# An eight-core trunk step divided at 1056 instead of 1184 columns, with tiles of 352 and 512

## The edit

The columns are divided into 1056 and 1024. The feed-forward tiles are three of 352 and two of 512 columns; the mixers take the 32 columns of the running streams and four tiles of 512, where they had 128, 512, 512, 512, 384 (HGRN2) and 384, 384, 384, 448, 448 (convolution). The input projection of HGRN2 is loaded for four groups of tiles, not five. The ring H has 22 places of 512 columns for 24 of 448, and the scratch arena is laid out for 1024 columns. The order of gate and up products that opened `ffn(0)` (two tiles first, for two row blocks, then the third) now opens `ffn(3)` too. The modes of the norms and the ranks of the order are other ones.

```diff
--- before.py
+++ after.py
@@ -32,19 +32,20 @@
 
 
 
-FT = tiles_of(0, [400, 392, 392, 448, 448])
-HT = tiles_of(0, [NS, 128, 512, 512, 512, 384])
-CT = tiles_of(0, [NS, 384, 384, 384, 448, 448])
+FT = tiles_of(0, [352, 352, 352, 512, 512])
+HT = tiles_of(0, [NS, 512, 512, 512, 512])
+CT = tiles_of(0, [NS, 512, 512, 512, 512])
 FA, FB = [0, 1, 2], [3, 4]
-HA, HB_ = [[0, 1], [2], [3]], [[4], [5]]
-
-CP = [[1, 2, 3], [4, 5]]
+HA, HB_ = [[0, 1], [2]], [[3], [4]]
+
+CP = [[1, 2], [3, 4]]
 WIDE = [sum(CT[i][1] for i in x) for x in CP]
-HW, NHB = 448, 24
+HW, NHB = 512, 22
 PT = 0.3
 NARROW = 6
-UNIT = [4.0, 0.6, 0.3, 4.8, 0.5, 0.1, 0.8, 1.1]
-HEAD = {'pe': -0.5, 'act': -0.7, 'dve': 0.0}
+LEAD = [0, 3]
+UNIT = [10.1, 0.4, 0.3, 5.0, 0.5, 0.3, 1.0, 0.4]
+HEAD = {'pe': 0.2, 'act': -0.2, 'dve': 0.0}
 assert all(sum(n for _, n in x) == T for x in (FT, HT, CT))
 
 LNG, LNB, LBO, NGO, BAO, BGO, WDWO, BDWO, CLGO, CLBO, B2O, NV = 0, 48, 96, 120, 121, 129, 137, 385, 393, 401, 409, 417
@@ -57,8 +58,9 @@
 LNI = {1: 0, 2: 1, 3: 2, 4: 3, 5: 4, 6: 5}
 
 
-MODE = {1: ('pqxe', 'px'), 2: ('pqxe', 'pq'), 3: ('pxe', 'pe'), 4: ('pxe', 'pqe'), 5: ('pq', 'px'), 6: ('px', 'pqe'), 7: ('p', 'e')}
-HALF = {1: 3, 2: 4, 3: 3, 4: 3, 5: 4, 6: 3, 7: 4}
+MODE = {1: ('pxe', 'pq'), 2: ('pqx', 'pqx'), 3: ('pxe', 'pqe'), 4: ('pqxe', 'pxe'), 5: ('pqx', 'pe'), 6: ('pxe', 'pqe'), 7: ('p', 'e')}
+HALF = {1: 3, 2: 3, 3: 3, 4: 3, 5: 3, 6: 3, 7: 3}
+LAST = len(HT) - 1
 
 
 def mode_of(s, i):
@@ -379,16 +381,17 @@
             if not first:
                 for ch in range(4 * g, 4 * g + 4):
                     load_dn(ch)
-            if first:
-
-                for f in tiles[:2]:
-                    unit(0, f)
-                for f in tiles[:2]:
-                    unit(1, f)
-                unit(0, tiles[2])
-                unit(1, tiles[2])
-                load_dn(0, [state["unit"]])
-            for j in js[2 if first else 0:6]:
+            lead = g == 0 and p in LEAD
+            if lead:
+
+                for j in (0, 1):
+                    for f in tiles[:-1]:
+                        unit(j, f)
+                unit(0, tiles[-1])
+                unit(1, tiles[-1])
+                if first:
+                    load_dn(0, [state["unit"]])
+            for j in js[2 if lead else 0:6]:
                 for f in tiles:
                     unit(j, f)
                 if first and 0 < j <= 4:
@@ -588,11 +591,11 @@
     chain = [("s0",)] * 8
     hgrn(HA, 0, chain, [first_in])
     ffn(2)
-    hgrn(HB_, 3, chain)
+    hgrn(HB_, len(HA), chain)
     st("sp", ("stp",), 0.2, chain, byt=524288)
     ffn(3)
     ffn(4)
-    st("dve", ("flip",), 0.2, [("ob", 5, h) for h in range(8)] + [("oadd", 5, d) for d in range(8)] + [("stp",)])
+    st("dve", ("flip",), 0.2, [("ob", LAST, h) for h in range(8)] + [("oadd", LAST, d) for d in range(8)] + [("stp",)])
     st("dve", ("hz",), dve_us(240), [("flip",)])
     st("sp", ("ldcc",), 0.2, [("flip",)], byt=245760)
     conv(0)
@@ -670,7 +673,7 @@
         ones = sb("ones", [128, 128], BF16)
         ident = sb("ident_sb", [128, 128], BF16)
         fz = sb("fz", [128, 2], F32)
-        ARENA_F = 14860
+        ARENA_F = 14528
         arena = sb("arena", [128, ARENA_F], F32)
         PS = [es.enter_context(nc.psum_tensor(f"ps{i}", [128, 512], F32)) for i in range(8)]
 
@@ -694,12 +697,12 @@
         SSB = [af(o0 + 14848 + 1024 * i, 256).rearrange("p (s v) -> p s v", v=128) for i in range(2)]
         WS = [ab(o0 + 16896 + 8192 * i, 4096) for i in range(2)]
         Y = af(0, 8 * WIDE[0]).rearrange("p (c t) -> p c t", t=WIDE[0])
-        UAT = [36864, 41592]
+        UAT = [32768, 36984]
         UBB = [af(b, 30 + WIDE[0]) for b in UAT]
-        halo = af(46320, 240).rearrange("p (c t) -> p c t", t=30)
-        U_s = af(47280, 8 * 2 * 46).rearrange("p (c s t) -> p c s t", s=2, t=46)
-        Y_s = af(50224, 256).rearrange("p (c t) -> p c t", t=32)
-        WCB = [ab(51248 + 4096 * i, 2048) for i in range(2)]
+        halo = af(41200, 240).rearrange("p (c t) -> p c t", t=30)
+        U_s = af(42160, 8 * 2 * 46).rearrange("p (c s t) -> p c s t", s=2, t=46)
+        Y_s = af(45104, 256).rearrange("p (c t) -> p c t", t=32)
+        WCB = [ab(46128 + 4096 * i, 2048) for i in range(2)]
         UWB = [ab(b, 2048) for b in UAT]
 
         vc = lambda col: vecs[:, col:col + 1]
@@ -1511,10 +1514,10 @@
             def flip():
 
                 for h in range(8):
-                    w8.wait_ge(*done("ob", 5, h))
+                    w8.wait_ge(*done("ob", LAST, h))
                     w8.wait_ge(*done("stss", h))
                 for d in range(8):
-                    w8.wait_ge(*done("oproj", 5, d))
+                    w8.wait_ge(*done("oproj", LAST, d))
                     w8.wait_ge(*done("oproj", 0, d))
                 w8.wait_ge(*done("stp"))
                 dve.memset(fz[:, 0:1], 0.0).then_inc(sem["flip"], 1)
@@ -1691,7 +1694,7 @@
 
             def stp():
                 for h in range(8):
-                    w8.wait_ge(*done("st", 5, h, 2))
+                    w8.wait_ge(*done("st", LAST, h, chunks(HT[LAST][1])[0] - 1))
                 sp.dma_start(out=so_p, in_=S_p[:]).then_inc(sem["stp"], 16)
 
             def ldcc():
```

## The computation

```python
def swiglu(x, w_gate, w_up, w_down):
    return (jax.nn.silu(x @ w_gate) * (x @ w_up)) @ w_down
...
def conv_mixer(x, cache, w_pw1, b_pw1, w_dw, b_dw, ln_g, ln_b, w_pw2, b_pw2):
    a, gate = jnp.split(x @ w_pw1 + b_pw1, 2, axis=-1)
    u = a * jax.nn.sigmoid(gate)
    u_ext = jnp.concatenate([cache.astype(u.dtype), u], axis=1)
    y = lax.conv_general_dilated(u_ext, w_dw[:, None, :].astype(u.dtype), window_strides=(1,), padding='VALID', ...) + b_dw
    y = jax.nn.silu(layer_norm(y, ln_g, ln_b))
    return y @ w_pw2 + b_pw2, u_ext[:, -(CONV_W - 1):]

def trunk(x, hgrn_state, conv_cache, w):          # D_MODEL 1024, D_FF 4096, N_HEADS 8, DEPTH 2
    for i in range(DEPTH):
        x = layer_norm(ALPHA * x + 0.5 * swiglu(x, ...[i, 0]), ...)
        m = hgrn2_mixer(x, ...) if i % 2 == 0 else conv_mixer(x, ...)
        x = layer_norm(ALPHA * x + m, ...)
        x = layer_norm(ALPHA * x + 0.5 * swiglu(x, ...[i, 1]), ...)
```

## The kernel as it stood

| | before |
|---|---|
| median of 3 runs | 3453.68 us (3451.83 to 3455.54) |
| profiled execution: time, span of the slowest core | 3453.6 us, 3452.1 us |
| TensorE busy (share of the span) | 3337.2 us (97%) |
| VectorE busy | 2155.0 us (62%) |
| ScalarE busy | 1378.5 us (40%) |
| DMA, HBM read | 543.17 MB |
| TensorE's first matmul starts | 14.68 us |
| TensorE's wait for GU weights, in all | 11.1 us in 5 waits |

### Its profile

One profiled execution on the slowest core, in us unless ns is written; L12 is line 12 of the kernel. 1 busy time (PEld: TensorE's weight loads), 2 busy tenths in 40 slices (PEclk: granted clock), 3 DMA queues, 4 the chain that ended last, 5 costly groups with the idle time before them and its releaser, 6 DMA issues.

```text
span 3452.1 us, 62198 instructions; the slowest of 8 cores (3432.8 to 3452.1 us)
## 1 busy us (share of the span) xinstructions
PE 3337.2 (97%) x20492; PEld 1867.3 (54%) x20492; DVE 2155.0 (62%) x3439; ACT 1378.5 (40%) x2340; POOL 247.1 (7%) x464
## 2 busy tenths in 40 slices
PE   7999999999999999989999999989999999999998
PEld 4555555555555565555555555545555555554444
DVE  3233655566676554262224899999865899996225
ACT  2111577767676663151112521252563321354113
POOL 0000000000000000000000000000000000000010
PEclk9999999999999999999999999999999999999999
DMA  7445467656543745423343554644344244425443
GB/s 143 71 87 91 74 117 133 103 98 112 102 83 65 126 81 100 74 50 59 55 71 62 86 86 80 83 74 75 67 86 81 49 80 80 69 38 124 86 82 90
DMA packets 91589, 291.13 MB, mean 84 GB/s; under 512 B 12560, under 2 KB 33552, under 8 KB 84880
## 3 DMA queue, kind: packets, MB, share of 16 engines
q0 software_dynamic: 73408, 266.53, 46.3%
q1 hardware_dynamic: 17872, 20.63, 2.0%
HBM read 543.17 MB, written 10.46 MB: 160 GB/s over the span
## 4 chain that ended last, share of the span: by engine, by line
PE 83%; DVE 5%; issue 5%; DMA 3%; ACT 3%; DVEq 0%; ACTq 0%; SPq 0%; POOL 0%; POOLq 0%
PE ps L822 79%; DMA GU<-wgu 2%; PE ps L904 1%; DMA arena<-win 1%; DVE xres L1355 1%; PE ps L874 1%; PE ps L859 1%; DVE xres L1317 1%; DMA xres<-x 1%; DVE xres L1349 1%; DVE xbf L1362 0%; DVE arena L1473 0%; ACT xbf L1076 0%; DVE arena L1554 0%; ACT xres L1084 0%
## 5 line engine op out<-in xcount | busy, mean ns | idle before, releaser
L822 PE MATMUL ps<-xbf,GU 128*128 128x392 bf16 (+2 forms) x10240 | 1852.6, 341 | 51.4 <-ACT xbf L1015 19.2
L822 PEld LDWEIGHTS ps<-xbf,GU 128*128 128x128 bf16 x10240 | 1000.3, 98 | 849.1 <-issue 75.7
L822 PE MATMUL ps<-H,DN 128*128 128x392 bf16 (+2 forms) x5120 | 930.0, 339 | 4.3 <-DVE H L1307 2.6
L1022 ACT ACTIVATE SG<-ps 128x392 f32<-128x392 f32 (+2 forms) x640 | 329.7, 517 | 1467.2 <-PE ps L822 1372.2
L1307 DVE TENSOR_TENSOR H<-SG,ps 128x392 bf16<-128x392 f32 (+2 forms) x640 | 373.6, 585 | 680.2 <-PE ps L822 643.8
L822 PEld LDWEIGHTS ps<-H,DN 128*128 128x128 bf16 x5120 | 497.2, 98 | 400.4 <-issue 11.2
L1554 DVE SCALAR_TENSOR_TENSOR arena<-arena,vecs_sb 128x1152 f32<-128x1152 f32 (+4 forms) x600 | 620.9, 1064 | 8.4 <-ACT arena L1232 3.6
L1317 DVE SCALAR_TENSOR_TENSOR xres<-ps,xres 128x448 f32<-128x448 f32 (+2 forms) x640 | 374.4, 587 | 299.5 <-PE ps L822 296.4
L822 PE MATMUL ps<-xbf,arena 128*128 128x384 bf16 (+4 forms) x2304 | 367.7, 311 | 10.0 <-issue 2.6
L1582 POOL DMA_DIRECT2D GU<-wgu x256 | 135.9, 531 | 2142.0 <-PE ps L822 2031.2
L822 PEld LDWEIGHTS ps<-xbf,arena 128*128 128x128 bf16 x2304 | 188.6, 97 | 163.5 <-issue 18.9
(11 more groups left out here) (119 smaller groups left out, 1752.7 us busy)
## 6 DMA issues: line engine op xcount, KB each, us to landing
GU<-wgu POOLq DMA_DIRECT2D x256, 512.0 KB, 6.3
DN<-wdn POOLq DMA_DIRECT2D x128, 512.0 KB, 10.9
arena<-win POOLq DMA_DIRECT2D x40, 1024.0 KB, 10.2
arena<-wp POOLq DMA_DIRECT2D x24, 512.0 KB, 6.1
arena<-wout POOLq DMA_DIRECT2D x10, 1024.0 KB, 9.7
xres<-x SPq DMA_DIRECT2D x4, 896.0 KB, 13.7
y<-xres SPq DMA_DIRECT2D x8, 448.0 KB, 2.6
xres<-x SPq DMA_DIRECT2D x4, 784.0 KB, 18.9
```

The source lines that it names most:

```text
L822: ins = pe.matmul(out, left(k), right(k), start=k == 0, stop=k == 7)
L1022: act.activation(sg_at(p, j, f), bank("gate", p, j, f)[:, :n], AF.Silu).then_inc(sem["silu"], 1)
```

## On the chip

The kernel now needs 0.77% more time.

The changed kernel is slower by a small but clear amount: the ratio to the kernel before is 1.0077, 95% interval 1.0063 to 1.0091, which is 3480 us against 3453.6. The plain median of its executions, 3511.92 us, holds some that were disturbed on the chip; the undisturbed ones lie at 3478.35 to 3479.72 us and only they are compared. The profiled execution spans 3476.7 us on its slowest core, 24.6 us more than the 3452.1 of before.

What follows compares the result with a forecast made beforehand. TensorE, busy 3337 of 3452 us, was taken as the bound, so time is its work plus idle time: 3453.7 + 35 - 6 - 7 - 5 - 1 + 1.5 = 3471 us, range 3435 to 3500.

Steps and rivals of the forecast that it cites:

- main step: Convolution of the second part beside the first part's feed-forward: VectorE becomes the longer engine, giving 35 us of new TensorE idle time.
- the sum behind the 35 us: Second convolution's stage: VectorE 27 us more, TensorE's filler 40 us less, its convolution 10 more; VectorE longer by some 50 us.
- Size of the imbalance: Second convolution's stage: VectorE the longer by some 50 us where both engines were equal.
- the share that is absorbed: End of the second convolution's stage: part of the 50 us, the filler's norm, about 20 us, can slide behind it.
- Price of a tap: Second part's convolution on VectorE: 1.04 ns a column; 180 taps gain 133 ns and 120 gain 67 ns, 32 us.
- TensorE's own work: Whole kernel: columns stay 2080, one mixer tile fewer takes away 256 HGRN2 and 192 convolution matmuls, about 6 us off.
- Waits for gate and up weights: Feed-forward of the second part: wider tiles cover 7 of 11 us of these waits.
- Start: Beginning of the kernel: the start comes 1 us sooner.
- Opening order of `ffn(3)`: Where the feed-forward starts after the first part's norm: the leading order saves some 5 us.
- Last norm: End of the kernel: a longer last norm adds 1.5 us.
- way to the other side: Second part reaches its convolution earlier, HGRN2 stages (about 40 us TensorE idle) close up: 3435 us; faster had chance 0.25.

## Afterwards

### Why the prediction was right

It forecast 3471 us (3435 to 3500) and slower as the likeliest outcome; the kernel takes 3480, 0.77% more. Its main step, that the stage of the second convolution loses its balance, was right, with idle time there up by 33.7 us for 35 forecast. But the sum behind the 35 us had its sizes wrong, and the whole came near partly because two things that it left out nearly cancelled.

The main cause. The columns are worked on in two parts, and one part's mixer runs beside the other part's feed-forward. In the stage where the convolution of the second part runs beside the feed-forward pass of the first part (`ffn(6)` of the eight passes `ffn(0)` to `ffn(7)`), TensorE and VectorE were both nearly full before: 494.6 and 478.2 us of 504. Moving 128 columns from the first part to the second gives VectorE longer taps (the convolution's multiply-adds, one instruction for each tap and feature row: 312 us for 278) and takes feed-forward products from TensorE (three tiles of 352 columns for 400, 392 and 392: 349 us for 400). TensorE runs out of feed-forward products at 3032 us, 93 us before the second part's norms are through, and its idle time in the stage grows from 9.4 to 43.1 us, 33.7 us.

That VectorE's work sets this stage is shown by runs. The kernel before, with nothing but these taps made 128 columns wider, took 3481 us, 30 us more. With one and the same order of steps on the new division the kernel took 3492 us with full taps and 3433 to 3437 us with taps of three quarters; with the full taps TensorE waited 33.7 us for VectorE's products of gate and up (`hmul`). And the new division with the old ranks and modes took 3550 us, so the new parameters aren't what costs. What the 51 us of feed-forward products that TensorE lacks add to the loss is argued and not shown: no run took them away alone.

Point by point:

- **Size of the imbalance: too small; the share that is absorbed: too small as well.** The prediction gave VectorE 27 us more in the stage, took 40 us of feed-forward products from TensorE and gave it 10 us of convolution products, which with the 7 us that lay between the engines before made VectorE the longer by some 50 us. Measured are about 32 us more for VectorE (38.6 between the two windows, less the pieces of neighbouring passes at their edges), 51 us less feed-forward (400 to 349) and 16 us more convolution products (74.7 to 90.4): by the same sum some 60 us. The 51 missed the 40 in good part because a gate or up product took 942.9 us/6144 = 153.5 ns at 352 columns and 173.6 at 392, so 0.50 ns a column, where the 0.41 was read between 392 and 448. The idle time grew by 33.7 us all the same. The prediction let about 20 of its 50 us slide behind the end of the stage, a guess, and took 35 where that gives 30. The two errors cancelled, which is luck.
- **Price of a tap: right.** 1.04 ns a column was read from taps of 896 and 448 columns, which gives 1277 and 744 ns at 1024 and 512; measured 1277 and 742. Of the Trainium skill, "VectorE: DVE Perf Modes", section on the TRN2 errata, bears on it: it gives (N + 151)/0.96 ns for an fp32 add of two tensors. The trace agrees for such an instruction (the fp32 subtraction of an HGRN2 head, 512 columns, 686 ns in the mean, the page's formula 691), while a tap, a scalar_tensor_tensor with a scalar for each partition, takes 1277 ns at 1024 where the formula gives 1224; for the tap the measurement decides.
- **TensorE's own work: right in sign.** 6 us less was forecast, 3.9 measured (3337.2 to 3333.3), at a mean granted clock of 0.984 for 0.992.
- **Waits for gate and up weights: right where it looked, too large in all.** 7 us were to go; in `ffn(7)`, a pass over the wider second part, 5.9 us of idle time went to zero. But over the whole kernel these waits fell only from 11.1 to 8.0 us, because 5.5 us of them are new in `ffn(0)`, a pass over the narrower first part. That the narrower tiles are the reason is argued, not tested.
- **Start: first product right, stage missed.** The first matmul starts at 13.9 us for 14.7, 1 us sooner as forecast. The idle time of the stage rose all the same, from 19.2 to 24.4 us, by those 5.5 us and by 4.5 us of waits for SiLU on ScalarE, while the waits for the cast input fell from 19.2 to 14.4 us.
- **Opening order of `ffn(3)` (two tiles first, for two row blocks): size as forecast.** 5 us forecast, 4.4 measured (idle 9.7 to 5.3 us); the wait for the last norm's rows fell from 8.7 to 4.2 us. No run separates this from the narrower tile. **Last norm:** 1.5 us more forecast, 2.0 measured.
- **HGRN2 stages: missed.** The sum had nothing for them; they stood only in its way to the other side. Their idle time fell from 37.1 to 22.7 us. TensorE's waits there, before (L955 is the first of the two output products of a head, `ho`; L915 the transpose, `htr`):

```profile
PE ps L955 <- DVE arena L1484: 13.0, 24, 1.0
PE ps L915 <- DVE arena L1426: 5.7, 9, 1.9
```

After (L958, L918 are the same lines):

```profile
PE ps L918 <- DVE arena L1429: 7.8, 5, 4.4
...
PE ps L958 <- DVE arena L1487: 0.6, 2, 0.3
```

The 13.0 us before `ho` are 0.6. With the new division and the old ranks and modes these stages held 50 us of idle time, so the division alone doesn't bring the gain and the new parameters do; which of them does was not tried.
- **Convolution of the first part: missed.** Its taps got fewer and no loss was forecast; idle time rose from 17.7 to 30.4 us. Before and after, the two longest waits there:

```profile
PE ps L822 <- ACT xbf L1076: 8.1, 2, 6.8
PE ps L822 <- DMA GU<-wgu: 4.2, 1, 4.2
```

```profile
PE ps L825 <- ACT xbf L1079: 13.5, 1, 13.5
PE ps L825 <- DMA arena<-wp: 7.6, 2, 6.8
```

The step from `ffn(4)` to `ffn(5)` waits for a norm's last rows (L1076 and L1079) 13.5 us for 8.1, and the convolution's second weights come late (7.6 us). Both tiles of that pass are wider now; that this is the reason is argued, not tested.

The two missed terms, -14.4 and +12.7 us, nearly cancel. Had only one of them come, the time would have been some 3467 or 3495 us. So the mechanism of the main term was right, and the nearness of the total to 3480 us was in part luck.

One expectation about the test failed in an instructive way. Shortening the second part's taps to 7/8 in the changed kernel, with every instruction in its place, was to bring the time to 3447 to 3457 us, about the kernel before; it took 3472 to 3478 us. VectorE lost 26 us of work and waited 21 us longer for the products of `ffn(6)` that it has to work on between the taps (19.5 + 9.4 for 5.4 + 2.3 us). Only when the steps were put in order anew, for taps of 3/4, did the time fall to 3433 to 3437 us.

### What to carry to other kernels

Where two halves of the data take turns, one giving VectorE work and the other giving TensorE filler (products that are ready while it would otherwise wait), the place of the cut is a balance: compare both engines' busy time in that stage and not over the span (before, VectorE was at 62% of the span and at 391.7 of the 400 us that mattered). Columns moved across the cut change both sides of that balance: VectorE had 34 us more of taps and TensorE 51 us less to do beside them, of which only the first was tested by itself (30 us of time). To test whether an engine's load bounds a stage of a statically ordered kernel, add work to it in the kernel that is in balance, or take work away and order the steps anew in both variants; taking work away under a fixed order shows only what the order lets through.

### What was not expected of the hardware

Idle time of TensorE costs a little more than its length. With only the second part's taps widened in the kernel before, nearly the same products of the stage took 504.1 us of busy time for 494.6 (504.1 for 493.7 on the same core of both), at a granted clock of 0.98 for 0.99. After the change, in the stretch with most gaps, 3032 to 3125 us, the granted clock was 0.78, a mean over time at 2.4 GHz and time at 1.2, with waits of 12.5, 4.6 and 11.7 us in it; over 2600 to 3150 us it was 0.96 for 0.99 before. The products of 512 columns took longer there: the 48 after the wait of 12.5 us took 13.1 us, 273 ns each, and the 16 after the wait of 4.6 us took 6.2 us, 389 ns each, where the gate and up products of that width take 907.3/4096 = 222 ns in the mean of the whole kernel. The Trainium skill, "TensorE: Matmul & The Clock Gate", section "Wait — 56ns, not 53.3ns?", gives the start-to-start time of a matmul at the full clock as N/2.4 GHz + 2.5 ns, 216 ns at 512 columns; 222 ns agrees within 3%.
